# Moving a half split of the weights inside the gate epilogues of the second layer

**Profiler page.** The page is one execution under the profiler, slowest core; times in us unless marked ns, Lnnn a source line. Parts: engine busy times, 40 slices in busy tenths (PEclk is TensorE's granted clock), DMA queues, the critical chain, the costliest instruction groups (busy, mean ns, idle before and its releaser), DMA issues.

```text
span 2933.5 us, 42546 instructions
## 1 busy us (share of the span) xinstructions
PE 2900.7 (99%) x15850; PEld 2402.8 (82%) x15850; DVE 1868.8 (64%) x3039; ACT 1304.6 (44%) x1997; POOL 106.0 (4%) x160
## 2 busy tenths in 40 slices
PE   8999999999999999999999999999999999999998
PEld 6777777777788788888887888888888888888887
DVE  3455544554677737777885677778876556565566
ACT  3433332322433534444555444445655445354455
POOL 0000010101000001111000000000000000000000
PEclk9999999999999999999999999999999999999999
DMA  9943443434355324334444444444545555555555
GB/s 383 350 190 152 157 160 146 170 148 169 137 226 222 120 101 152 128 147 152 167 159 161 169 175 157 178 163 161 196 182 196 194 188 189 195 182 196 186 197 189
DMA packets 76729, 527.48 MB, mean 180 GB/s; under 512 B 8864, under 2 KB 11424, under 8 KB 13984
## 3 DMA queue, kind: packets, MB, share of 16 engines
q1 hardware_dynamic: 72448, 513.83, 47.3%
q0 software_dynamic: 2688, 8.91, 0.9%
q10 hardware_dynamic: 1440, 2.60, 0.3%
HBM read 523.22 MB, written 2.10 MB: 179 GB/s over the span
## 4 chain that ended last, share of the span: by engine, by line
PE 95%; DVE 3%; ACT 1%; DMA 1%; issue 0%; ACTq 0%; POOL 0%; DVEq 0%; POOLq 0%
PE bank L1888 26%; PE bank L1891 13%; PE bank L1878 9%; PE bank L1879 9%; PE bank L1880 9%; PE bank L2292 4%; PE bank L2291 4%; PE bank L2293 4%; PE bank L1924 2%; PE bank L1925 2%; PE bank L1926 2%; PE bank L1937 2%; PE bank L2065 1%; PE bank L2100 1%; PE bank L1990 1%; PE bank L1947 1%
## 5 line engine op out<-in xcount | busy, mean ns | idle before, releaser
L1107 DVE TENSOR_TENSOR w_lo<-raw,w_hi 128x1024 fp32r<-128x1024 f32 x784 | 948.0, 1225 | 556.2 <-ACT w_hi L606 554.5
L606 ACT ACTIVATE w_hi<-raw 128x1024 fp32r<-128x1024 f32 x784 | 821.2, 1056 | 724.2 <-DMA raw<-stream 287.1
L1878 PE MATMUL bank<-x,w_hi 128*128 128x512 f32 x1120 | 442.4, 395 | 1.2 <-DVE x L1187 1.2
L1879 PE MATMUL bank<-x,w_hi 128*128 128x512 f32 x1120 | 436.3, 390 | 0.0
L1880 PE MATMUL bank<-x,w_lo 128*128 128x512 f32 x1120 | 436.2, 389 | 0.0
L619 ACT ACTIVATE z<-bank 128x512 f32<-128x512 f32 x256 | 153.0, 598 | 425.6 <-PE bank L1891 271.1
L1888 PE MATMUL bank<-xs,w_hi 128*128 128x512 f32 x1184 | 304.9, 397 | 0.8 <-DVE xs L1187 0.8
L1878 PEld LDWEIGHTS bank<-x,w_hi 128*128 128x128 f32 x1120 | 210.2, 188 | 84.2 <-issue 40.8
L1888 PE MATMUL bank<-mlp_x,w_hi 128*128 128x512 f32 x1024 | 257.1, 393 | 0.0
L1880 PEld LDWEIGHTS bank<-x,w_lo 128*128 128x128 f32 x1120 | 210.3, 188 | 44.6
L1888 PEld LDWEIGHTS bank<-xs,w_hi 128*128 128x128 f32 x1184 | 213.0, 189 | 41.0 <-DVE xs L1187 2.2
(11 more groups left out here) (334 smaller groups left out, 3564.7 us busy)
## 6 DMA issues: line engine op xcount, KB each, us to landing
raw<-stream SPq DMA_DIRECT2D x488, 1024.0 KB, 4.8
res<-tokens POOLq DMA_DIRECT2D x8, 512.0 KB, 9.6
work<-tokens POOLq DMA_DIRECT2D x16, 256.0 KB, 3.1
out<-res SPq DMA_DIRECT2D x8, 256.0 KB, 2.5
gain_sb<-final_gain ACTq DMA_DIRECT2D x1, 1024.0 KB, 6.4
table_sb<-tables ACTq DMA_DIRECT2D x1, 640.0 KB, 4.5
pool_sb<-pool_w POOLq DMA_DIRECT2D x8, 64.0 KB, 5.1
work<-lam_in ACTq DMA_DIRECT2D x1, 256.0 KB, 4.0
```

The lines of the kernel that those rows point to most:

```text
L606: own.inc(act.activation(w_hi[:, 2 * unit.parity + g, :], raw[:, unit.slot, g * HALF:(g + 1) * HALF], ACT.Copy), hi_done, 2 * unit.number ...
L1107: own.inc(dve.tensor_tensor(w_lo[:, n, :], raw[:, unit.slot, g * HALF:(g + 1) * HALF], w_hi[:, n, :].bitcast(F32), ALU.subtract), lo_done, ...
L1878: pe.matmul(bank[:, :], hi, tile(k)[:, 0, :], start=k == 0, stop=False)
L1879: pe.matmul(bank[:, :], hi, tile(k)[:, 1, :], start=False, stop=False)
```

**Starting point.**

| what | value |
|---|---|
| median of 3 runs | 2937.52 us (2937.26 to 2938.79) |
| profiled execution, its own time | 2935.21 us |
| span of its trace | 2933.5 us |
| PE busy | 2900.7 us (99%) |
| DVE busy | 1868.8 us (64%) |
| ACT busy | 1304.6 us (44%) |
| PE's waits listed from 1140 to 1470 us, in all | 4.0 us |
| half splits on DVE (L1107) | 784, mean 1225 ns |

**Reference program.**

```python
parts_l = jnp.split(hl @ w_in[l], SPLIT_POINTS, axis=-1)
...
s = jnp.einsum('bqhid,bkhid->bhiqk', qb.astype(jnp.float32) * ATTN_SCALE, k_all.astype(jnp.float32))
p = jax.nn.softmax(s, axis=-1)
a = p[:, :, 0] - lam * p[:, :, 1]
...
y_conv = _short_conv(cu, cb, cc, cg, conv_w_l)          # silu(cg) * ...
y_attn = jax.nn.silu(ag) * _diff_subln(att, subln_g_l, lam_init)
y_pool = _multiscale_pool(pu, pg, pool_w_l, pool_scale_l) # silu(pg) * ...
return jnp.concatenate([y_conv, y_attn, y_pool], axis=-1) @ w_out_l
```

**Change tried.** In the second layer's gate slots DVE makes the second half split directly behind the reciprocal of the gate, inside `epilogue`. Before, it made it at the end of the slot, behind the products that use the reciprocal and, in an ag slot, behind the maxima of the scores. The first half split, ACT and TensorE are left as they were.

```diff
-            def slot(unit, epilogue, before=None, after=None, last=False, between=None, late=False, tail=None):
+            def slot(unit, epilogue, before=None, after=None, last=False, between=None, late=False, tail=None, split_inside=False):
...
                 own.inc(epilogue(z[:, unit.bank, :]), z_used, unit.taken + 1)
                 if after:
                     after()
-                if not (last or between):
+                if not (last or between or split_inside):
                     rest_half(unit.ahead(2), 1)
...
                         own.inc_own(dve.reciprocal(se[:, 0:t_y], se[:, 0:t_y]))
+                        if l == 1:
+                            rest_half(unit.ahead(2), 1)
                         own.wait_own()
...
-                    slot(unit, epilogue, before, after, between=first_tiles, late=l == 1, tail=tail)
+                    slot(unit, epilogue, before, after, between=first_tiles, late=l == 1, tail=tail, split_inside=l == 1 and gate is not None)
```

**Forecast.** TensorE was taken to bound the second layer's twelve-slot groups; eight heads times 1.15 to 1.22 us give 9.2 to 9.8 us, and 2937.5 plus 9.4 is 2946.9 us, range 2943.0 to 2949.0.

**Outcome.** New time over old: 1.0028, so close to no change.

The change made the kernel slower: 2947.32 us (median of 8 runs, 2945.93 to 2948.09) against 2938.39 us (8 runs, 2937.06 to 2939.11), 8.93 us more; the ratio is 1.0028, with a 95% interval of 1.0020 to 1.0037. The profiled execution took 2947.66 us, its span 2946.0 us.

What follows compares the result with a forecast made beforehand.

Steps and rivals of the forecast that it cites:

- The main cause: Second layer's ag slots: the split's 1.22 us come first, so score maxima and ACT's exponentials start about 1.2 us later.
- the earlier split gains nothing: Twelve-slot groups: no narrow product is listed as waiting for w_lo, so placing the split earlier should gain nothing.
- DVE cannot use the time it saves behind the maxima: Behind the maxima, DVE already waits 1.34 us for ACT's rounding before the next split; it only waits longer.
- the path has no slack: Maxima to second four transposes: waits of 0.19 and 0.8 us there; each head should stop TensorE about 1.2 us more.
- the cg and pg slots count nothing: Gate slots cg and pg: no exponentials behind them, split and products merely swap places, nothing counted.
- The size per head: Eight heads, two per group in four groups: 1.15 to 1.22 us each, 9.2 to 9.8 us in sum.

**Why the prediction was right.**

2946.9 us was forecast, and 2947.32 measured: a loss of 9.4 us, and 8.93 came. That the two times lie only 0.4 us apart is in part luck: the loss was put 0.5 us too high, and the time of before, 2937.5 us from three runs, 0.9 us too low (2938.39 from eight). The mechanism and the size of the loss are not luck, as the runs named below show.

**The main cause.** In the second layer DVE takes the maxima of a head's scores in each ag slot, and ACT cannot start the exponentials without them. The split moved ahead of them and made them 1.08 us late. Behind the exponentials come ACT's rounding of the next weights, DVE's next split, DVE's weighing and TensorE's transposes, each waiting for the one before, with no slack: TensorE stood for 1.08 us more at each of eight heads, 8.67 us in the trace. With the early split in these slots alone the kernel took 2946.92 us, and its first seven heads 311.42 us, as with the change in full (311.47; 303.89 before). With the weighing moved ahead of DVE's next split the kernel took 2939.24 us with the full change and 2938.33 without it, so nothing of the loss was left.

**That the earlier split gains nothing: right for the time.** The forecast rested on no product of the twelve-slot groups being listed as waiting for a split (w_lo), and none is listed after either. It passed over one listed wait for w_lo of 1.5 us behind the last group, in the middle of the first product of the layer's output, for a half that the last pg slot splits. The earlier split cut that wait to 0.4 us, but TensorE's waits for its other operand, x, next to it grew from 1.7 to 2.2 us, and with the early split in the cg and pg slots alone the time was as before.

**That DVE cannot use the time it saves behind the maxima: right.** Its idle time for ACT's rounding grew from 1.34 to 2.46 us, 1.12 us. Here, moving an instruction out of its place in front of a wait only lengthened the wait.

**That the path has no slack: right.** This was read from two small waits at the transposes, 0.19 us at the weights' load and 0.8 us at the last head. That such short waits mean no slack was an inference, and it held: the maxima came 1.08 us late, and 1.08 us arrived at TensorE per head.

The Trainium skill states, in "PSUM — Partial Sum Buffer", section "Engine vs sequencer instructions", that the queues of ScalarE, VectorE and GpSimdE are strict FIFO. The traces agree: the maxima needed nothing of the split, and yet started 1.08 us later behind it, and weighing that stood behind a split waiting 2.46 us for ACT stayed there until its place in the program was changed. (ACT is ScalarE, DVE is VectorE; FIFO is first in, first out.)

**That the cg and pg slots count nothing: right.** With the early split in those slots alone the kernel took 2938.43 us, ratio 0.9995 (0.9986 to 1.0004).

**The size per head: a little high.** 1.15 to 1.22 us were put in (a split took 1.22 us in its old place), and 1.08 came. The split does not need the reciprocal, so it started 1.67 us after the reciprocal's start, where the product that needs it had started after 1.79; it took 1.16 us in its new place; and the product followed 0.04 us behind it. The earlier start saves 0.12 us: 1.16 - 0.12 + 0.04 = 1.08. What counts is by how much the following instruction moves, not how long the inserted one takes.

**What to carry to other kernels.**

Before an instruction is moved ahead in an engine's queue, look at what it is moved ahead of, and which other engine waits for that. If the moved one has slack and the overtaken ones release a chain through a second engine, the move costs the delay of the overtaken ones, times the number of turns (here 1.08 us, eight times). Short waits at the far end of such a chain (0.2 us here) are a sign that it is tight; the remedy that the runs showed was to give the chain room at another place in the queue, after which the order of split and maxima did not matter.

**What was not expected of the hardware.**

TensorE's granted clock falls for a short stretch at the end of the second layer, and this goes with a part of the 12.5 us between the spans that the change does not explain. Windows of 20 us of the changed kernel, then of the kernel before, then of the kernel before with the weighing first (columns: window, its length, busy time and instructions of PE, PEld, DVE, ACT, POOL, granted clock, DMA share, GB/s):

```profile
1440.00:1460.00 20.00, 17.80 (x83) 14.27 (x83) 17.35 (x31) 8.92 (x13) 0.00 (x0) 0.83 0.56 195
```

```profile
1440.00:1460.00 20.00, 20.00 (x115) 17.58 (x115) 18.61 (x31) 9.99 (x15) 0.00 (x0) 1.00 0.56 201
```

```profile
1420.00:1440.00 20.00, 17.13 (x79) 13.64 (x79) 18.78 (x33) 9.70 (x21) 1.01 (x2) 0.83 0.54 194
```

1.00 is 2.4 GHz; a mean of 0.83 is a part of the window at 1.2. Ahead of the fall the changed kernel's TensorE had waited 0.39, 0.94 and 1.26 us within some 4 us, for w_lo and x. But the kernel before had 1.55, 1.25 and 0.43 us of such waits there and kept 1.00 in its trace, and the kernel before with the weighing first, which makes its gate splits in the same places and had waits of 1.61 and 1.26 us there, fell to 0.83. From the eighth head's second transposes to the first sums over the output the trace of before takes 29.65 us, that of the changed kernel 31.55, those with the early split in the ag slots alone or in cg and pg alone 31.58 and 31.95. So it is the one trace of before that was spared, and the fall is not put down to the change; what decides it was not tried. That trace was a short execution, too: it took 2935.21 us, and the shortest of the 41 runs of before took 2936.67.

The 1.9 us in front of the first head lie where both kernels run the same program, and the clock differs there as well. At the end of the first layer the same products start at 971.53 us before and 971.76 after, 0.23 us apart, and at 986.88 and 988.77, 1.89 us apart. The granted clock from 960 to 980 and from 980 to 1000 us is 0.91 and 1.00 before, and 0.88 and 0.95 after: 0.08 of a window more is missing, 1.6 us at full clock.
